# Which attention weights stay unsplit, and where the mixing weights get their norm scale

### What is the reference?

```python
mask = kpos[None, :] < qpos[:, None]
log_keep = jnp.where(mask, jax.nn.log_sigmoid(-z), 0.0)
suffix = lax.cumsum(log_keep, axis=3, reverse=True) - log_keep
a = jnp.where(mask, jnp.exp(jax.nn.log_sigmoid(z) + suffix), 0.0)
attn_out = jnp.einsum("bhqk,bhkd->bhqd", a, vf)
...
mixed = jnp.concatenate([rms_norm(conv_out, g_conv[l]), rms_norm(attn_out, g_attn[l])], axis=-1)
mix = jnp.matmul(mixed, w_out[l])
h = layer_norm(DEEPNORM_ALPHA * h + mix, ln_mix_g[l], ln_mix_b[l])
```

### Which lines change?

In attention the odd pairs on the diagonal become split like the even ones; only odd pairs off the diagonal stay whole. Buffers and semaphore counts follow the two kinds, and each kind has three buffers, not two. In mixing the first tile of channels is squared and split ahead of the weight slices; the gain is no longer applied in a pass of its own (VectorE), but inside the high part (ScalarE, with a scale) and the low part (VectorE, multiply and subtract).

```diff
--- before.py
+++ after.py
@@ -517,7 +517,7 @@
     n_pairs = 2 * n_steps
     QT = BANK // P
     PAIR = 2 * P
-    Z, S_BUFS, K_BUFS, E_BUFS, W_BUFS = 2, 5, 3, 4, 2
+    Z, S_BUFS, K_BUFS, E_BUFS, W_BUFS = 2, 5, 3, 4, 3
     SCAN_LAG, TURN_LAG, VALUE_LAG = 1, 3, 5
     n_slots = n_pairs + VALUE_LAG + 2
 
@@ -537,7 +537,24 @@
         return n % 2 == 0 and diagonal(n)
 
     def plain(n):
-        return n % 2 == 1
+        return n % 2 == 1 and not diagonal(n)
+
+
+
+    of_kind = [[n for n in range(n_pairs) if plain(n) == kind] for kind in (False, True)]
+    place = [sum(plain(k) == plain(n) for k in range(n)) for n in range(n_pairs)]
+
+    def buffer(n):
+        return place[n] % W_BUFS
+
+    def used_by(n):
+        return of_kind[plain(n)][place[n] - W_BUFS] if place[n] >= W_BUFS else None
+
+    def split_tiles(n):
+        return 2 * sum(not plain(k) for k in range(n))
+
+    def plain_tiles(n):
+        return 2 * sum(plain(k) for k in range(n))
 
     with ExitStack() as ctx:
         m_ = Memory(nc, ctx)
@@ -636,13 +653,13 @@
                 def high(n, i):
                     t, kts = 2 * n + i, width(n, i) // P
                     act.wait_ge(turned, t + 1)
-                    if n >= 2 * W_BUFS and i == 0:
-                        act.wait_ge(valued, n - 2 * W_BUFS + 1)
+                    if i == 0 and used_by(n) is not None:
+                        act.wait_ge(valued, used_by(n) + 1)
                     if plain(n):
-                        act.copy(wts[n // 2 % W_BUFS][:, 0:kts, i * P:(i + 1) * P], tr_ps[i][:, 0:kts, :]
+                        act.copy(wts[buffer(n)][:, 0:kts, i * P:(i + 1) * P], tr_ps[i][:, 0:kts, :]
                                  ).then_inc(wts_ready, 1)
                     else:
-                        act.copy(wts_hi[n // 2 % W_BUFS][:, 0:kts, i * P:(i + 1) * P], tr_ps[i][:, 0:kts, :]
+                        act.copy(wts_hi[buffer(n)][:, 0:kts, i * P:(i + 1) * P], tr_ps[i][:, 0:kts, :]
                                  ).then_inc(wts_hi_ready, 1)
 
                 for slot in range(n_slots):
@@ -696,9 +713,9 @@
                     if plain(n):
                         return
                     kts, cols = width(n, i) // P, slice(i * P, (i + 1) * P)
-                    dve.wait_ge(wts_hi_ready, n + i + 1)
-                    dve.tensor_tensor(wts_lo[n // 2 % W_BUFS][:, 0:kts, cols], tr_ps[i][:, 0:kts, :],
-                                      wts_hi[n // 2 % W_BUFS][:, 0:kts, cols].bitcast(F32), ALU.subtract
+                    dve.wait_ge(wts_hi_ready, split_tiles(n) + i + 1)
+                    dve.tensor_tensor(wts_lo[buffer(n)][:, 0:kts, cols], tr_ps[i][:, 0:kts, :],
+                                      wts_hi[buffer(n)][:, 0:kts, cols].bitcast(F32), ALU.subtract
                                       ).then_inc(wts_lo_ready, 1)
 
                 for slot in range(n_slots):
@@ -746,9 +763,9 @@
                     pe.wait_ge(weighted, 2 * n + i + 1)
                     if n >= 1:
                         if plain(n - 1):
-                            pe.wait_ge(wts_ready, n - 1 + i)
+                            pe.wait_ge(wts_ready, plain_tiles(n - 1) + i + 1)
                         else:
-                            pe.wait_ge(wts_lo_ready, n - 1 + i + 1)
+                            pe.wait_ge(wts_lo_ready, split_tiles(n - 1) + i + 1)
                     for kt in range(width(n, i) // P):
                         mm = pe.transpose(tr_ps[i][:, kt, :], share[n % S_BUFS][:, i, kt * P:(kt + 1) * P],
                                           const["ident"][:])
@@ -763,12 +780,12 @@
                         if g >= 1:
                             pe.wait_ge(out_ready, g)
                     if plain(n):
-                        pe.wait_ge(wts_ready, n + 1)
-                        parts = (wts[n // 2 % W_BUFS],)
+                        pe.wait_ge(wts_ready, plain_tiles(n) + 2)
+                        parts = (wts[buffer(n)],)
                         v = vals[b][:].bitcast(F32)
                     else:
-                        pe.wait_ge(wts_lo_ready, n + 2)
-                        parts = (wts_hi[n // 2 % W_BUFS], wts_lo[n // 2 % W_BUFS])
+                        pe.wait_ge(wts_lo_ready, split_tiles(n) + 2)
+                        parts = (wts_hi[buffer(n)], wts_lo[buffer(n)])
                         v = vals[b]
                     tiles = 2 * (n % 2) + 2 if diagonal(n) else QT
                     for kt in range(tiles):
@@ -818,7 +835,7 @@
         logit_ps = m.ps("m_logit_ps", [P, BANK])
 
         row_gain_landed, params_landed = m.sem("m_row_gain_landed"), m.sem("m_params_landed")
-        w_gained, w_hi_ready, w_lo_ready = m.sem("m_w_gained"), m.sem("m_w_hi_ready"), m.sem("m_w_lo_ready")
+        w_hi_ready, w_lo_ready = m.sem("m_w_hi_ready"), m.sem("m_w_lo_ready")
         const_ready = m.sem("m_const_ready")
         ch_landed = [m.sem(f"m_ch_landed{i}") for i in range(2)]
         h_landed = [m.sem(f"m_h_landed{i}") for i in range(2)]
@@ -890,10 +907,6 @@
                 load_row(act, shift[:], ln_b, params_landed)
                 act.preload_act_table_set("sqrt_and_others")
                 act.wait_ge(const_ready, 3)
-                for k in range(KC):
-                    act.wait_ge(w_gained, k + 1)
-                    act.copy(w_hi[:, k, :], w_raw[:, k, :]).then_inc(w_hi_ready, 1)
-
                 act.sem_inc(squared, 2)
                 act.sem_inc(rms_root, 1)
                 act.sem_inc(tr_copied, 1)
@@ -904,6 +917,10 @@
                     act.wait_ge(attn_ready, t + 1)
                     act.activation(square[b][:], ch_raw[b][:], ACT.Square).then_inc(squared, 1)
                     act.copy(ch_hi[b][:], ch_raw[b][:]).then_inc(ch_hi_ready, 1)
+
+                def split_next(t, b, use):
+                    if not (isinstance(t, int) and t == 0):
+                        split(t, b, use)
 
                 def scale_residual(t, b, use):
                     act.wait_ge(h_landed[b], 16 * use + 16)
@@ -930,7 +947,13 @@
                     act.copy(logits[:, bass.ds(t, 1), :].rearrange("p t e -> p (t e)"), logit_ps[:, 0:EXPERTS]
                              ).then_inc(logits_copied, 1)
 
-                skewed(act, (0, split), (1, scale_residual), (1, normalise), (2, copy_transpose), (3, copy_logits))
+                split(0, 0, 0)
+                act.wait_ge(row_gain_landed, 16)
+                act.wait_ge(w_landed, 16)
+                for k in range(KC):
+                    act.activation(w_hi[:, k, :], w_raw[:, k, :], ACT.Copy, scale=row_gain[:, k:k + 1]
+                                   ).then_inc(w_hi_ready, 1)
+                skewed(act, (0, split_next), (1, scale_residual), (1, normalise), (2, copy_transpose), (3, copy_logits))
 
             @block.vector
             def _(dve):
@@ -939,16 +962,6 @@
                 dve.sem_inc(conv_added, 1)
                 dve.wait_ge(row_gain_landed, 16)
                 dve.wait_ge(w_landed, 16)
-                for k in range(KC):
-                    dve.tensor_scalar(w_raw[:, k, :], w_raw[:, k, :], row_gain[:, k:k + 1], None, ALU.mult
-                                      ).then_inc(w_gained, 1)
-                    if k:
-                        dve.wait_ge(w_hi_ready, k)
-                        dve.tensor_tensor(w_lo[:, k - 1, :], w_raw[:, k - 1, :], w_hi[:, k - 1, :].bitcast(F32),
-                                          ALU.subtract).then_inc(w_lo_ready, 1)
-                dve.wait_ge(w_hi_ready, KC)
-                dve.tensor_tensor(w_lo[:, KC - 1, :], w_raw[:, KC - 1, :], w_hi[:, KC - 1, :].bitcast(F32),
-                                  ALU.subtract).then_inc(w_lo_ready, 1)
 
                 def split(t, b, use):
                     dve.wait_ge(squared, t + 3)
@@ -985,8 +1002,14 @@
                     dve.wait_ge(scaled, t + 1)
                     dve.tensor_tensor(rows[b][:], rows[b][:], gain[:], ALU.mult).then_inc(gained, 1)
 
+                split(0, 0, 0)
+                for k in range(KC):
+                    dve.wait_ge(w_hi_ready, k + 1)
+                    dve.scalar_tensor_tensor(w_lo[:, k, :], w_raw[:, k, :], row_gain[:, k:k + 1],
+                                             w_hi[:, k, :].bitcast(F32), ALU.mult, ALU.subtract
+                                             ).then_inc(w_lo_ready, 1)
                 dve.wait_ge(params_landed, 48)
-                skewed(dve, (0, split), (1, normalise))
+                skewed(dve, (0, split_next), (1, normalise))
 
             @block.tensor
             def _(pe):
```

### What did one profiled run look like?

One profiled execution on the slowest core, in us unless ns is written; L12 is line 12 of the kernel. 1 busy time (PEld: TensorE's weight loads), 2 busy tenths in 40 slices (PEclk: granted clock), 3 DMA queues, 4 the chain that ended last, 5 costly groups with the idle time before them and its releaser, 6 DMA issues. The chain is left out here.

```text
span 2619.8 us, 34911 instructions
## 1 busy us (share of the span) xinstructions
PE 2210.0 (84%) x11980; PEld 1892.4 (72%) x11981; DVE 1359.8 (52%) x1537; ACT 1231.2 (47%) x1453; POOL 864.7 (33%) x645
## 2 busy tenths in 40 slices
PE   2699999997799999995999389999999898999900
PEld 2488878886677777774888278888888787888800
DVE  7411222222688888885666654443445545444357
ACT  3211110000688888884333045555656666655433
POOL 4200000000566666661111033333333434342346
PEclk9999999999899999997999579999999999999955
DMA  5344331112533333302333257666577979775776
GB/s 224 105 120 121 112 96 41 40 40 56 167 73 73 73 73 73 73 9 61 121 112 98 111 211 270 240 240 256 212 267 253 327 256 326 263 266 213 275 295 250
DMA packets 177259, 425.30 MB, mean 162 GB/s; under 512 B 10144, under 2 KB 42912, under 8 KB 173088
## 3 DMA queue, kind: packets, MB, share of 16 engines
q1 hardware_dynamic: 151232, 333.50, 38.1%
q0 software_dynamic: 15408, 56.11, 6.5%
q10 hardware_dynamic: 10544, 34.74, 3.4%
HBM read 332.03 MB, written 92.27 MB: 162 GB/s over the span
## 5 line engine op out<-in xcount | busy, mean ns | idle before, releaser
L479 PE MATMUL p_proj_ps<-h_tr,p_w_hi 128*128 128x512 f32 x1536 | 475.9, 391 | 11.6 <-DVE p_w_lo L363 11.6
L1411 DVE TENSOR_TENSOR e_w_lo<-w_raw,e_w_hi 128x2048 fp32r<-128x2048 f32 x128 | 306.8, 2438 | 296.4 <-ACT e_w_hi L1372 296.4
L625 POOL TENSOR_TENSOR a_share<-a_share,a_left 128x512 f32<-128x512 f32 (+2 forms) x320 | 331.8, 1041 | 211.2 <-DVE a_left L690 202.4
L1372 ACT CAST e_w_hi<-w_raw 128x2048 fp32r<-128x2048 f32 x192 | 356.0, 1907 | 92.3 <-PEq L74 54.5
L1346 POOL TENSOR_TENSOR e_w_lo<-w_raw,e_w_hi 128x2048 fp32r<-128x2048 f32 x64 | 300.0, 4708 | 228.4 <-ACT e_w_hi L1372 228.4
L479 PEld LDWEIGHTS p_proj_ps<-h_tr,p_w_hi 128*128 128x128 f32 x1536 | 288.4, 188 | 71.7 <-issue 12.1
L479 PE MATMUL p_proj_ps<-h_tr,p_w_lo 128*128 128x512 f32 x768 | 299.7, 390 | 0.0
L1462 PE MATMUL e_half_ps<-e_w_hi,e_tok_tr 128*128 128x256 f32 x1536 | 280.3, 281 | 0.0
L1462 PE MATMUL e_out_ps<-e_w_hi,e_hid_tr 128*128 128x512 f32 x768 | 264.6, 416 | 0.0
L690 DVE TENSOR_TENSOR_SCAN a_left<-a_keep,a_left,a_zero_ps 128x513 f32<-128x513 f32 x192 | 239.8, 1268 | 26.5 <-ACT a_keep L671 26.5
L1462 PE MATMUL e_gate_ps<-e_w_hi,e_tok_tr 128*128 128x512 f32 x768 | 251.4, 399 | 2.4 <-DVE e_tok_tr L1416 2.4
(11 more groups left out here) (217 smaller groups left out, 3964.6 us busy)
## 6 DMA issues: line engine op xcount, KB each, us to landing
w_raw<-w_gate_in SPq DMA_DIRECT2D x32, 2048.0 KB, 10.3
w_raw<-w_up_in SPq DMA_DIRECT2D x32, 2048.0 KB, 11.4
w_raw<-w_down_in SPq DMA_DIRECT2D x32, 2048.0 KB, 8.9
y_scratch<-e_result ACTq DMA_DIRECT2D x48, 512.0 KB, 7.6
qk_scratch<-p_qk_out SPq DMA_DIRECT2D x32, 512.0 KB, 3.6
p_w_raw<-w_in_in POOLq DMA_DIRECT2D x25, 512.0 KB, 4.8
n_rows<-x_in SPq DMA_DIRECT2D x4, 2048.0 KB, 16.7
h_scratch<-n_rows SPq DMA_DIRECT2D x16, 512.0 KB, 2.6
```

The costliest lines, as they stand in the source:

```text
L479: last = pe.matmul(proj_ps[tg][:], w[parity][:, k, :], h[:, k, tg * BANK:(tg + 1) * BANK], start=n == 0, stop=n == len(terms) - 1)
L625: pool.tensor_tensor(share_now, share_now, left[n % E_BUFS][:, i, after], ALU.mult).then_inc(weighted, 1)
L1372: act.copy(part(hi[w], h), part(raw[w], h)).then_inc(hi_ready[w], 1)
L1411: dve.tensor_tensor(part(lo[w], h), part(raw[w], h), part(hi[w], h).bitcast(F32), ALU.subtract).then_inc(lo_ready[w], 1)
```

### What were the times without the change?

| what | before |
|---|---|
| median of 3 runs | 2619.28 us (2619.24 to 2620.84) |
| time of the profiled execution | 2621.33 us |
| its span | 2619.8 us |
| attention (670 to 1196 us): busy TensorE / VectorE / ScalarE / GpSimd | 476.12 / 424.92 / 431.78 / 329.87 us |
| start of mixing (1200 to 1222 us): the same | 0.59 / 17.40 / 13.51 / 0.00 us |
| mixing, 1250 to 1420 us: the same | 170.00 / 106.61 / 66.32 / 28.96 us |
| granted TensorE clock in those three | 0.99 / 0.50 / 1.00 |
| the turn (L753) idle until VectorE's low part (L700), whole span | 30.8 us |

### What did the forecast say?

Attention was taken as bound by a loop of waits with no engine full, mixing by TensorE after an idle opening. 2619.3 - 2 (attention) - 11 (mixing) = 2606 us, range 2596 to 2616.

### Did it help?

New time over old: 0.9971, so close to no change.

| | before | after |
|---|---|---|
| median, 8 runs each | 2619.81 us (2618.97 to 2621.32) | 2612.16 us (2609.57 to 2616.12) |
| ratio after / before | | 0.9971, 95% interval 0.9960 to 0.9982 |
| time of the profiled execution, its span | 2621.33, 2619.8 us | 2610.9, 2609.4 us |

A forecast was written before the change was run, and what follows sets the result against it.

The forecast's parts named there:

- the start of mixing: Mixing's opening: first channel load and splitting go ahead of the weight copies, TensorE idles less; 11 us gained.
- the rest of mixing: Mixing after its first tile: bound by TensorE, so it simply moves up by 11 us.
- the first tile of mixing: Mixing's first tile: split by 1210, low parts until about 1220, products end near 1224 instead of 1235; 11 us.
- the 7.5 us: Start of mixing: time from the channels' first load to TensorE's start, assumed to stay 7.5 us.
- The balance in attention: Odd diagonal pairs: TensorE relieved of 17 us, VectorE given 39 us of low parts; net 2 us gained, plus or minus 9.
- its path: Attention's loop (turn, high part, low part, turn): next turn waits for the added low part, which pushes the following scan back.
- The way to the other side: Attention diagonal: VectorE bounds, each added low part delays the turn over 0.5 us; 32 us lost, 2623 us; no separate chance.
- The third buffer: Attention's buffers: the third only keeps the longer run of split pairs from waiting; no size given.

### Why was the prediction right in direction and too large?

Forecast were 13 us, 2 from attention and 11 from the start of mixing; measured are 7.65 us (4.7 to 10.5). The 2612 us measured lie inside the range of 2596 to 2616 us, in its slower half.

**The main cause of the gain is the start of mixing.** With the mixing part alone the kernel took 0.9963 of the time before, 9.7 us less; with the attention part alone 1.0004, no change that can be told from none. In the traces, mixing from its first transfer to TensorE's first sum of its second tile takes 27.2 us instead of 36.0, and everything later simply starts sooner. That the rest of mixing is TensorE's and moves up was right: 9.5 us at the second tile, 9.5 us at the last logit product.

**The term that was mis-sized is the first tile of mixing: 11 us forecast, 8.8 us measured.** I kept the 7.5 us that lay before between the channels' load and TensorE's start. It became 10.5 us (1199.94 to 1210.40): the load takes 7.0 us to the first square instead of 4.15. Now at the very start of the stage, it runs beside the stage's other first loads, with the DMA engines 91% busy from 1198 to 1208 us, where before they were 67% busy from 1213 to 1221 us. With two parameter rows of 512 KB loaded only afterwards it took 5.4 us; that half of the stretch is shown, the cause of the other half stays open. The load also went out about 1.4 us sooner within the stage than I had allowed, which by luck hid part of the miss: I had put it behind ScalarE's table load, and it was issued 0.13 us after that began. So TensorE started 1.1 us later than forecast, counted from the stage's start. The other 1.1 us of the miss lie between there and the end of the tile, 15.1 us instead of 14. I had set that end by eight low parts and the products behind them; in fact the low parts, 1.2 us apart, kept ahead, and TensorE's own 48 products ended it, 12.9 us with the first eight at the lower clock. With the gain left a pass of its own, the low parts (1.8 us apart) did set the pace: with the new order but the old gain pass the second tile came at 31.2 us. By the traces order and folding are each worth about half.

The Trainium skill, DMA: Bandwidth & Descriptors, section Bandwidth, puts the fabric ceiling of the 16 ports into SBUF at 435 GB/s. The window with the engines 91% busy moved 244 GB/s, so it was well under that in bytes; no run here shows what held it there.

**The balance in attention was nearly right, its path was not.** The sizes held: TensorE was to be relieved of 17 us and was busy 15.6 us less; an added low part of 384 columns takes 0.53 us, where 0.54 was estimated; VectorE was to be busy 39 us more, and is 27.6 us more by its busy time (the rows of the added low parts last 37 us, but neighbouring rows overlap). That one offsets the other was forecast as 2 us gained; with the attention part alone the kernel took 1.0004 of the time before, with an interval from 1.3 us gained to 3.4 us lost, and the two halves taken singly show it: the shorter products without the added low parts brought 12.0 us, the added low parts without the shorter products cost 11.3 us. So the forecast that the two would nearly cancel was right, and that they cancel this closely is luck within a range of 9 us either way. Where I was wrong is the wait by which it is given back. I had the next turn waiting for the added low part, and the following scan pushed back. The turns' wait for low parts grew by 3.5 us only, and TensorE's turns waited no longer than before for GpSimd's weights, which need the scans (18.8 us after, 21.0 us before). What grew most, from 5.2 to 16.6 us, is TensorE's wait at the head of each group for VectorE to take the finished group out of the one PSUM accumulator, and the added low parts stand just ahead of that in VectorE's order. It is at 16.6 to 16.8 us in every kernel that has the added low parts, with the long products too, and at 3.5 us with the short products and no added low parts. That the low parts give the gain back is shown by these runs; that they do it by their place is read from the waits. Whether placing the take-out ahead of them, or a second accumulator, would keep the 12 us was not tried.

**The way to the other side** that I named, every added low part delaying the next turn by over 0.5 us, did not come about: with them added to the kernel before, turns waited for them 2 times, 1.7 us in all, and in the full change about 10 times, some 4 us in all.

The third buffer had nothing to win against the kernel before, where no copy or high part of ScalarE waited for a value product; how long the longer run of split pairs would wait without it is not shown, as no run took it away.

Of the remaining distance, 7.65 us by the medians of the full change against 9.7 us for its mixing part alone, nothing has to be explained: the intervals overlap, and attention of the same code differs by 4 us from trace to trace.

### What carries over to other kernels?

Work taken off a busy engine and given to another is worth what the receiving engine's program order leaves of it: list what stands behind the added instructions in that engine's order, here the scan and the release of the accumulator, and look for who waits for those, not only for who waits for the new result. A load moved to the very start of a stage meets all the stage's other first loads; take its duration from a stretch that is as full as the new one. And where an engine prepares operands for another, compare the two paces (here 1.2 us per slice against 1.4 us of products per slice and 1.8 us with the separate pass): a pass folded in pays only until the other engine sets the pace.

### What did the runs show of the hardware that was not expected?

The load of the first tile's channels, 512 KB with the second tile's 512 KB issued right behind it, took 4.15 us from issue to first use in the kernel before, where the parameter rows had landed, and 6.98 us beside them; with those later it took 5.44 us.

ScalarE's table load of 1.28 us did not hold back the semaphore increments that stand behind it in ScalarE's program: the load that needs them was issued 0.13 us after the table load began (1199.81 and 1199.94).

The value product of an odd diagonal pair takes TensorE 1.44 us with whole float32 operands and 0.96 us as two products of split operands, so here the whole ones cost 1.5 times the split ones.
